# First loads of a fused encoder step: two weight halves on ScalarE's DMA queue, first rows of x in thirds

## The chip, the cores and the metric

One Trainium2 chip, all 8 of its cores. Each core runs the same program on its own 128 positions of the prompt and one of the eight decode rows. The metric is the device time of the slowest core in microseconds (us), as the median of several executions; lower is better.

## What is computed

One inference step of an encoder layer. This is the part that the first 40 us of the kernel work on:

```python
proj = x @ w_in                      # x: (T, 1024); columns of w_in: FoX q/k/v | forget logits | GLA q/k/v | gates
qa, ka, va, fa, qb, kb, vb, rb, a1, ga, gb = jnp.split(proj, _split_points(), axis=-1)
logf = jax.nn.log_sigmoid((fa + b_fgate).astype(jnp.float32))
oa = fox_mixer(qa, ka, va, logf, past)                     # attention with a forget gate
la = jax.nn.log_sigmoid((a1 @ w_a2 + b_a2).astype(jnp.float32)) / GLA_TAU
ob, S_fin = gla_mixer(qb..., kb..., vb..., la..., gla_S0)  # gated linear attention
...
x1 = layer_norm(ALPHA * x + merged @ w_o, ...)             # then ConvFFN, a second norm, a third one
```

## The kernel before

**Tiles.** x is kept transposed: its 1024 features are 8 "rows" k = 0..7, each a tile of 128 partitions x 1042 positions (896 of the past, 146 own ones). A weight chunk is 128 output columns of a matrix: 8 blocks of 128x128, one for each row k, 512 KB in all. PE (TensorE) walks through 228 chunks in an order written down once, in a list PLAN, which all engines follow.

**hi and lo.** For the chunks that decide the keys and values of the past, every fp32 product is made of three fp32r matmuls (`split_mm`, L543 to L545): w_hi by x_hi, w_hi by x_lo, w_lo by x_hi. x_hi (`xph`, in the profile `xp_hi_r`) is x rounded by ScalarE (ACT, L1035), and x_lo (`xpl`, `xp_lo_r`) is x minus x_hi by VectorE (DVE, L1294). The weights are treated in the same way (`ring_hi_r`, `ring_lo_r`). The 1042 columns are cut in three pieces (THIRDS: 348, 348, 346), one PSUM bank each, so that a chunk needs 9 matmuls for each row k.

**The first two chunks.** Two key chunks, h = 0 and h = 1, are made together (`first_two`). Their weights come in halves (512 columns, that is rows k = 0..3, then k = 4..7; `load_half`, `split_half`). Until now all loads are issued by SyncE (SP) in one queue: row 0 of x, first half of chunk 0, row 1 of x, first half of chunk 1, row 2, the forget weights, row 3, and so on. ACT and DVE follow PLAN: `xin` k (round and subtract row k) and then `split0` k (round and subtract a half). PE takes rows 0 and 1 for h = 0, then rows 0 and 1 for h = 1, and from row 2 on both chunks for each row. After row 3 come the first small products for the forget logits (L564).

**Before that** PE multiplies a tile of ones WAKE times (`wake`, L582), each of which is two passes in the trace.

**Semaphores.** s_xh and s_xl count the rounded and the subtracted tiles of x; s_w0h and s_w0l those of the four halves. PE waits for s_xl and s_w0l before the nine matmuls of a chunk and row (`first_keys`).

Of the kernel before, what the change touches and what calls it, by code (L numbers as in the profile page):

```python
# [26 lines left out]
D = 1024  # L27
KT = D // P
# [23 lines left out]
XC = NP + W  # L52
FA = 32
LOW = (32, 64, 96)
THIRDS = ((0, 348), (348, 696), (696, XC))
# [45 lines left out]
NPG = NPL + 2  # L101
CHUNKS = NPG + KT

WAKE = 5
LATE = 16
DN_ORDER = [(o, k) for ks in (range(LATE), range(LATE, NC_FF)) for o in range(2) for k in ks]
DN_ORDER += [(o, k) for o in range(2, KT) for k in range(NC_FF)]
# [35 lines left out]
def build(nc, wts, wfa, xnat, xall, xown, pown, params, padm, clf, ck, cv, s0,  # L143
          o_y, o_k, o_v, o_f, o_st, o_ss, o_cv):
    ctx = ExitStack()
    with ctx:
# [80 lines left out]
        ring = at("ring", SLOTS, D)  # L227
# [6 lines left out]
        xph, xpl = rounded("xp_hi", KT, XC), rounded("xp_lo", KT, XC)  # L234
# [97 lines left out]
        def step(name, *args):  # L332
            PLAN.append((name, *args))

        for k in range(KT):
            step("xin", k)
            if k < 2:
                step("split0", k, 0)
            if k in (3, 4):
                step("split0", k - 3, 1)  # L340
        step("split", 2)
# [186 lines left out]
        def _(pe):  # L528
# [12 lines left out]
            def split_mm(out, w, l, x, y, first, last):  # L541

                mm(out, w, x, start=first, stop=False)  # L543
                mm(out, w, y, start=False, stop=False)  # L544
                return mm(out, l, x, start=False, stop=last)  # L545
# [13 lines left out]
            def small_logits(o, g, half):  # L559
# [5 lines left out]
                if half == 1:  # L565
                    ins.then_inc(filled("fa", g), 1)

            def first_keys(o, h, k):

                pe.wait_ge(s_xl, k + 1)  # L570
                pe.wait_ge(s_w0l, 1 + h + (k >= 4) * 2)
                w, l = [a.rearrange("p (k c) -> p k c", k=KT) for a in (ring_h[h], ring_l[h])]
                for g, (c0, c1) in enumerate(THIRDS):
                    ins = split_mm(o[g][:, 0:c1 - c0], w[:, k, :], l[:, k, :], xph[:, k, c0:c1], xpl[:, k, c0:c1], k == 0, k == KT - 1)
                    if k == KT - 1:
                        done(NKB + h, ins, "kb", h, g)
# [7 lines left out]
            def first_two():  # L584

                wake()
                o = [[take(pe, "kb", h, g) for g in range(3)] for h in range(2)]
                of = [take(pe, "fa", g) for g in range(2)]
                for h in range(2):
                    for k in range(2):  # L590
                        first_keys(o[h], h, k)
                for k in range(2, KT):
                    for h in range(2):
                        first_keys(o[h], h, k)
                    if k == 3:
                        pe.wait_ge(s_wfa, 16)
                        for g in range(2):
                            small_logits(of[g], g, 0)
                for g in range(2):
                    small_logits(of[g], g, 1)  # L600
                of.append(take(pe, "fa", 2))
                for half in range(2):
                    small_logits(of[2], 2, half)
# [421 lines left out]
        def _(act):  # L1025
# [8 lines left out]
            def copy(out, in_, scale=1.0):  # L1034
                return act.activation(out, in_, ACT.Copy, scale=scale)  # L1035
# [136 lines left out]
            def ffn(c):  # L1172
                if c < NC_FF:
                    act.wait_ge(s_cvd, 2 * c + 2)
                    y = yc[:, 2 * (c % 2) + 1, :]
                    act.activation(y, y, ACT.Gelu_apprx_tanh).then_inc(s_gel, 1)  # L1176

            for s, *a in PLAN:
                if s == "split":
                    split(*a)  # L1180
                elif s == "split0":
                    split_half(*a)
                elif s == "xin":
                    k = a[0]
                    act.wait_ge(s_xi[k], 16)
                    copy(xph[:, k, :], xpr[k]).then_inc(s_xh, 1)
                elif s == "both":
                    both(*a)
                elif s == "first":
# [91 lines left out]
        def _(dve):  # L1281
# [11 lines left out]
            def minus(out, a, hi):  # L1293
                return dve.tensor_tensor(out, a, hi.bitcast(F32), ALU.subtract)  # L1294
# [344 lines left out]
            def gate(j):  # L1639
# [3 lines left out]
                if j == KT - 1:  # L1643
                    gate_apply(j)

            for s, *a in PLAN:
                if s == "split":
                    split(*a)
                elif s == "split0":
                    split_half(*a)  # L1650
                elif s == "xin":
                    k = a[0]
                    dve.wait_ge(s_xh, k + 1)
                    minus(xpl[:, k, :], xpr[k], xph[:, k, :]).then_inc(s_xl, 1)
                elif s == "fsum":
                    forget_logits()
                elif s == "forget":
                    forget()
                elif s == "biasT":
                    dve.tensor_copy(bias, product(dve, "bias")[:, 0:TILES * H_A].rearrange("p (t h) -> p t h", h=H_A)).then_inc(drained("bias"), 1)  # L1660
                    o = product(dve, "biasS")
                    dve.tensor_copy(biasS[:, 0:PAST], o[:, 0:PAST])
                    dve.tensor_tensor(biasS[:, PAST:KS], o[:, PAST:KS], const(C_MASKS, DEC_T), ALU.add).then_inc(drained("biasS"), 1)
                elif s == "dec1":
                    dec1(*a)
                elif s == "dec2":
                    dec2(*a)
                elif s == "KT":
                    o = product(dve, "KT", a[0])
                    dve.wait_ge(s_kth, a[0] + 1)  # L1670
                    minus(ktl[:, a[0], :], o, kth[:, a[0], :]).then_inc(drained("KT", a[0]), 1)
                elif s == "decO":
                    own_decay()
                elif s == "FS":
                    fox_scores(2 * a[0])
                    fox_scores(2 * a[0] + 1)
                elif s == "FM":
                    fox_max(*a)
                elif s == "FB":
                    fox_shift(*a)  # L1680
                elif s == "FX":
                    fox_sums(*a)
                elif s == "FP":
                    fox_out(*a)
                elif s == "SS":
                    sample_scores()
                elif s == "SQ":
                    sample_queries()
                elif s == "SX":
                    sample_probs()  # L1690
                elif s == "SP":
                    sample_out()
                elif s == "lvA":
                    level_log(*a)
                elif s == "lvB":
                    level_scale(*a)
                elif s == "lvC":
                    level(*a)
                elif s == "Shalo":
                    for g in range(2):  # L1700
                        state("Sh", g, S_lo, S_p, 2)
                elif s == "states":
                    if a[0] < 2:
                        state("Sm", a[0], S_f, S_lo, 1)
                    else:
                        state("Ss", a[0] - 2, s0t, s0t, 0)
                elif s == "ogate":
                    square_sums()
                    gate_out()
                elif s == "oscale":  # L1710
                    scale_out()
                elif s == "ao":
                    j = a[1]
                    if j == 0:
                        dve.wait_ge(s_act_r, 2)
                    o = product(dve, "ao", j)[:, 0:2 * W].rearrange("p (a c) -> p a c", a=2)
                    dve.tensor_tensor(m[:, 2 * j:2 * j + 2, :], o, gA[:, 2 * j:2 * j + 2, :], ALU.mult).then_inc(drained("ao", j), 1)
                elif s == "bo":
                    bo(*a)
                elif s == "wo":  # L1720
                    wo(*a)
                elif s == "lnc":
                    norm_centre(*a)
                elif s == "lnq" and a[0] == 2:
                    rest_mean()
                elif s == "lnq":
                    square_pair(a[0], KT // 2 - 2)
                    square_pair(a[0], KT // 2 - 1)
                elif s == "lnx":
                    norm_out(*a)  # L1730
                elif s == "up":
                    up(*a)
                elif s == "ffn":
                    ffn(*a)
                elif s == "dn":
                    down(*a)
                elif s == "gate":
                    gate(*a)
# [88 lines left out]
        def _(sp):  # L1827
# [14 lines left out]
            def load_half(h, half):  # L1842
                c = slice(half * D // 2, (half + 1) * D // 2)
                sp.dma_start(ring[:, h, c], wts[h][:, c]).then_inc(s_w0[2 * half + h], 16)

            for k in range(KT):
                sp.dma_start(xpr[k], xall[:, k, :]).then_inc(s_xi[k], 16)
                if k < 2:
                    load_half(k, 0)
                if k in (3, 4):  # L1850
                    load_half(k - 3, 1)
                if k == 2:
                    sp.dma_start(wfat, wfa).then_inc(s_wfa, 16)
# [151 lines left out]
```

## Time and profile before

| what | value |
|---|---|
| median of 3 runs | 568.41 us (566.92 to 568.47) |
| profiled execution, its own time | 568.04 us |
| its span, slowest core (core 3) | 565.8 us |
| spans of all cores | 560.8 to 565.8 us |
| busy: PE, DVE, ACT, POOL | 98%, 44%, 35%, 8% of the span |
| DMA | 92.65 MB, mean 164 GB/s |

The span goes from the first to the last instruction of a core; the profiled execution's own time holds 2.2 us besides. PE is busy nearly all the time. Busy matmuls overlap in the records: one of 348 columns lasts 0.32 us and the next starts 0.16 us after it.

### The profile page before, as it was taken

The numbers are of one execution on the slowest core, as the hardware profiler recorded it, in microseconds if no ns is written. First come the engines' busy times: TensorE is split into PE (matmuls) and PEld (weight loads), VectorE is DVE, ScalarE is ACT, GpSimd is POOL, SyncE is SP. The second block draws the span as 40 slices with busy tenths as digits, with TensorE's granted clock in tenths as the row PEclk, the third lists the DMA queues.
The fourth block names the chain that finished last, engine by engine and source line by source line (L and its number), as shares of the span: only waits on it lengthen the run. The fifth ranks groups of instructions, "written<-read, shape, count | busy, mean of one in ns | idle before, by whom it ended". The sixth has DMA issues, their size and how long they took to land.

```text
span 565.8 us, 10109 instructions; the slowest of 8 cores (560.8 to 565.8 us)
## 1 busy us (share of the span) xinstructions
PE 552.3 (98%) x4123; PEld 528.5 (93%) x4123; DVE 248.7 (44%) x610; ACT 197.0 (35%) x396; POOL 47.1 (8%) x140
## 2 busy tenths in 40 slices
PE   7999999999999999999999999999999999999992
PEld 4989999999999888999999999999999999999992
DVE  3612524350017566544844305323686666500375
ACT  4543568861157453323342424001400000000454
POOL 0000000000001011000000000001233333210001
PEclk9999999999999999999998999999999999999997
DMA  8961111121135323552753534888588999898741
GB/s 229 306 198 37 38 39 39 41 71 38 37 112 169 98 71 111 153 173 93 224 154 113 180 115 149 265 263 253 164 264 246 302 284 290 253 290 266 237 139 42
DMA packets 26301, 92.65 MB, mean 164 GB/s; under 512 B 2936, under 2 KB 3848, under 8 KB 26128
## 3 DMA queue, kind: packets, MB, share of 16 engines
q1 hardware_dynamic: 26256, 92.01, 52.6%
q8 instruction: 33, 0.54, 0.4%
q14 instruction: 12, 0.10, 0.1%
HBM read 89.66 MB, written 2.34 MB: 163 GB/s over the span
## 4 chain that ended last, share of the span: by engine, by line
PE 96%; DMA 1%; DVE 1%; ACT 1%; SPq 0%; issue 0%; ACTq 0%; DVEq 0%
PE ps L556 41%; PE ps L543 11%; PE ps L545 10%; PE ps L544 10%; PE ps L924 8%; PE ps L687 3%; PE ps L701 1%; PE ps L767 1%; PE ps L724 1%; DMA x_raw_raw<-xall 1%; PE ps L808 1%; PE ps L826 1%; PE ps L650 1%; PE ps L564 1%; PE ps L755 1%; PE ps L658 1%
## 5 line engine op out<-in xcount | busy, mean ns | idle before, releaser
L556 PE MATMUL ps<-sb 128*128 128x146 f32 (+1 forms) x1824 | 236.8, 289 | 0.0
L556 PEld LDWEIGHTS ps<-sb 128*128 128x128 f32 x1824 | 231.3, 190 | 1.4 <-issue 0.7
L1035 ACT ACTIVATE sb<-ps 128x146 f32<-128x146 f32 (+5 forms) x135 | 48.2, 385 | 145.8 <-PE ps L545 82.2
L543 PE MATMUL ps<-xp_hi_r,ring_hi_r 128*128 128x348 f32 (+1 forms) x288 | 93.7, 325 | 1.5 <-DVE xp_lo_r L1294 0.8
L544 PE MATMUL ps<-xp_lo_r,ring_hi_r 128*128 128x348 f32 (+1 forms) x288 | 92.7, 322 | 0.0
L545 PE MATMUL ps<-xp_hi_r,ring_lo_r 128*128 128x348 f32 (+1 forms) x288 | 92.7, 322 | 0.0
L1291 DVE SCALAR_TENSOR_TENSOR sb<-sb 128x146 f32<-128x146 f32 (+2 forms) x178 | 59.8, 389 | 42.3 <-ACT sb L1041 39.2
L543 PEld LDWEIGHTS ps<-xp_hi_r,ring_hi_r 128*128 128x128 f32 x288 | 54.3, 188 | 4.2 <-DVE xp_lo_r L1294 3.2
L544 PEld LDWEIGHTS ps<-xp_lo_r,ring_hi_r 128*128 128x128 f32 x288 | 54.4, 189 | 0.1
L545 PEld LDWEIGHTS ps<-xp_hi_r,ring_lo_r 128*128 128x128 f32 x288 | 54.3, 188 | 0.0
L924 PE MATMUL ps<-sb 128*128 128x146 f32 x352 | 44.0, 287 | 0.0
L924 PEld LDWEIGHTS ps<-sb 128*128 128x128 f32 x352 | 43.9, 189 | 0.0
L1176 ACT ACTIVATE sb<-sb 128x146 f32<-128x146 f32 x22 | 7.2, 325 | 78.9 <-DVE sb L1291 78.9
L1291 DVE SCALAR_TENSOR_TENSOR sb<-sb,ps 128x146 f32<-128x146 f32 (+1 forms) x28 | 10.1, 378 | 49.1 <-PE ps L924 35.9
L1162 ACT ACTIVATE sb<-sb 128x146 f32<-128x146 f32 x8 | 3.3, 417 | 79.2 <-DVE sb L1544 79.2
L1294 DVE TENSOR_TENSOR ring_lo_r<-sb,ring_hi_r 128x1024 fp32r<-128x1024 f32 (+2 forms) x22 | 23.2, 1071 | 13.9 <-ACT ring_hi_r L1035 13.8
L543 PE MATMUL ps<-kt_hi_r,ring_hi_r 128*128 128x512 f32 x56 | 22.7, 405 | 0.0
L1779 POOL TENSOR_SCALAR sb<-sb 128x146 f32<-128x146 f32 x44 | 20.4, 473 | 26.5 <-DVE sb L1610 26.3
L1294 DVE TENSOR_TENSOR kt_lo_r<-ps,kt_hi_r 128x512 fp32r<-128x512 f32 x7 | 4.4, 681 | 40.4 <-ACT kt_hi_r L1035 40.4
L544 PE MATMUL ps<-kt_lo_r,ring_hi_r 128*128 128x512 f32 x56 | 22.1, 395 | 0.0
L545 PE MATMUL ps<-kt_hi_r,ring_lo_r 128*128 128x512 f32 x56 | 22.1, 395 | 0.0
L1035 ACT ACTIVATE ring_hi_r<-sb 128x1024 fp32r<-128x1024 f32 (+2 forms) x22 | 20.7, 945 | 1.4 <-DMA sb<-xnat 0.8
(183 smaller groups left out, 553.9 us busy)
## 6 DMA issues: line engine op xcount, KB each, us to landing
sb<-wts SPq DMA_DIRECT2D x146, 512.0 KB, 4.7
x_raw_raw<-xall SPq DMA_DIRECT2D x8, 521.0 KB, 10.7
sb<-xnat SPq DMA_DIRECT2D x8, 448.0 KB, 3.5
sb<-params SPq DMA_DIRECT2D x1, 1597.5 KB, 21.1
sb<-wts SPq DMA_DIRECT2D x4, 256.0 KB, 8.6
sb<-xown SPq DMA_DIRECT2D x1, 584.0 KB, 22.1
o_y<-sb SPq DMA_DIRECT2D x4, 146.0 KB
sb<-ck SPq DMA_DIRECT2D x1, 512.0 KB, 7.6
```

Source lines behind the costliest of these rows:

```text
L543: mm(out, w, x, start=first, stop=False)
L544: mm(out, w, y, start=False, stop=False)
L545: return mm(out, l, x, start=False, stop=last)
L556: ins = mm(out, w[:, k0 + k, :], x[:, k, :], start=(k == 0), stop=(k == nk - 1))
L564: ins = mm(o[r:r + FA, 0:c1 - c0], wfat[:, k, :], xpr[k][:, c0:c1], start=(half == 0), stop=(half == 1))
L687: ins = mm(o[:, 0:P], gt[:, k, h], w[:, k, :], start=(k == 0), stop=(k == KT - 1))
L924: ins = mm(dn_bank[out][:, 0:W], w[:, i, :], h_all[:, k, :], start=(k == 0), stop=(k == NC_FF - 1))
L1035: return act.activation(out, in_, ACT.Copy, scale=scale)
L1176: act.activation(y, y, ACT.Gelu_apprx_tanh).then_inc(s_gel, 1)
L1291: return dve.scalar_tensor_tensor(out=out, in0=in0, scalar=scalar, in1=in1, op0=op0, op1=op1)
L1294: return dve.tensor_tensor(out, a, hi.bitcast(F32), ALU.subtract)
L1779: pool.tensor_scalar(y[:, a, :], u[:, a, 0:W], tap(0, a, c), tap(3, a, c), ALU.mult, ALU.add).then_inc(s_cv0, 1)
```

## The change

The first halves of chunks 0 and 1 are issued by ScalarE, ahead of its other work, and SyncE's queue begins with rows 0, 1 and 2 of x. For rows 0 and 1 the weight half is rounded and subtracted ahead of the row, and the row is rounded and subtracted in three pieces, for each of which PE waits on its own. PE takes both chunks for row 0, then both for row 1. WAKE goes from 5 to 3.

```diff
-WAKE = 5
+WAKE = 3
...
         for k in range(KT):
-            step("xin", k)
             if k < 2:
                 step("split0", k, 0)
+                for third in THIRDS:
+                    step("xin", k, slice(*third))
+            else:
+                step("xin", k, slice(0, XC))
             if k in (3, 4):
                 step("split0", k - 3, 1)
...
+            def pieces(k):
+                return 3 * min(k + 1, 2) + max(k - 1, 0)
+
             def first_keys(o, h, k):
-                pe.wait_ge(s_xl, k + 1)
+                if k > 1:
+                    pe.wait_ge(s_xl, pieces(k))
                 pe.wait_ge(s_w0l, 1 + h + (k >= 4) * 2)
...
                 for g, (c0, c1) in enumerate(THIRDS):
+                    if k < 2:
+                        pe.wait_ge(s_xl, 3 * k + g + 1)
...
-                for h in range(2):
-                    for k in range(2):
-                        first_keys(o[h], h, k)
-                for k in range(2, KT):
+                for k in range(KT):
                     for h in range(2):
                         first_keys(o[h], h, k)
...
+            for h in range(2):
+                act.dma_start(ring[:, h, 0:D // 2], wts[h][:, 0:D // 2]).then_inc(s_w0[h], 16)
...
                 elif s == "xin":
-                    k = a[0]
+                    k, c = a
                     act.wait_ge(s_xi[k], 16)
-                    copy(xph[:, k, :], xpr[k]).then_inc(s_xh, 1)
+                    copy(xph[:, k, c], xpr[k][:, c]).then_inc(s_xh, 1)
...
+            pieces = 0
...
-                    k = a[0]
-                    dve.wait_ge(s_xh, k + 1)
-                    minus(xpl[:, k, :], xpr[k], xph[:, k, :]).then_inc(s_xl, 1)
+                    k, c = a
+                    pieces += 1
+                    dve.wait_ge(s_xh, pieces)
+                    minus(xpl[:, k, c], xpr[k][:, c], xph[:, k, c]).then_inc(s_xl, 1)
...
             for k in range(KT):
                 sp.dma_start(xpr[k], xall[:, k, :]).then_inc(s_xi[k], 16)
-                if k < 2:
-                    load_half(k, 0)
```

ACT's first instructions before: the table load, then row and half by turns (`x_past_in` are the rows of x as they land, `first_weights_in` the halves).

```order
L1035 ACT_TABLE_LOAD
L1035 ACTIVATE xp_hi_r_57<-x_raw0_raw_59 128x1042 [waits x_past_in0]
L1035 ACTIVATE ring_hi0_r_49<-sb 128x512 [waits first_weights_in0]
L1035 ACTIVATE xp_hi_r_57<-x_raw0_raw_59 128x1042 [waits x_past_in1]
L1035 ACTIVATE ring_hi1_r_50<-sb 128x512 [waits first_weights_in1]
L1035 ACTIVATE xp_hi_r_57<-x_raw0_raw_59 128x1042 [waits x_past_in2]
```

ACT's first instructions now:

```order
L1185 DMA sb<-wts 128x512 x2
L1041 ACT_TABLE_LOAD
L1041 ACTIVATE ring_hi0_r_49<-sb 128x512 [waits first_weights_in0]
L1041 ACTIVATE xp_hi_r_57<-x_raw0_raw_59 128x348 [waits x_past_in0] x2
L1041 ACTIVATE xp_hi_r_57<-x_raw0_raw_59 128x346 [waits x_past_in0]
L1041 ACTIVATE ring_hi1_r_50<-sb 128x512 [waits first_weights_in1]
L1041 ACTIVATE xp_hi_r_57<-x_raw0_raw_59 128x348 [waits x_past_in1] x2
L1041 ACTIVATE xp_hi_r_57<-x_raw0_raw_59 128x346 [waits x_past_in1]
L1041 ACTIVATE xp_hi_r_57<-x_raw0_raw_59 128x1042 [waits x_past_in2]
```

Two DMA issues now stand ahead of the table load; each half comes ahead of its row, so row 1 stands behind the half of chunk 1. DVE's order is the same, with the subtraction in the place of the rounding.

PE before, from the last wake products to the start of h = 0, row 1:

```order
L582 MATMUL ps<-sb 128x512 x4
L543 MATMUL ps<-xp_hi_r_57,ring_hi0_r_49 128x348 [waits first_weights_lo_ready,x_lo_ready]
L544 MATMUL ps<-xp_lo_r_58,ring_hi0_r_49 128x348
L545 MATMUL ps<-xp_hi_r_57,ring_lo0_r_52 128x348
L543 MATMUL ps<-xp_hi_r_57,ring_hi0_r_49 128x348
L544 MATMUL ps<-xp_lo_r_58,ring_hi0_r_49 128x348
L545 MATMUL ps<-xp_hi_r_57,ring_lo0_r_52 128x348
L543 MATMUL ps<-xp_hi_r_57,ring_hi0_r_49 128x346
L544 MATMUL ps<-xp_lo_r_58,ring_hi0_r_49 128x346
L545 MATMUL ps<-xp_hi_r_57,ring_lo0_r_52 128x346
L543 MATMUL ps<-xp_hi_r_57,ring_hi0_r_49 128x348 [waits first_weights_lo_ready,x_lo_ready]
```

PE now, the same place:

```order
L591 MATMUL ps<-sb 128x512 x2
L546 MATMUL ps<-xp_hi_r_57,ring_hi0_r_49 128x348 [waits x_lo_ready,first_weights_lo_ready]
L547 MATMUL ps<-xp_lo_r_58,ring_hi0_r_49 128x348
L548 MATMUL ps<-xp_hi_r_57,ring_lo0_r_52 128x348
L546 MATMUL ps<-xp_hi_r_57,ring_hi0_r_49 128x348 [waits x_lo_ready]
L547 MATMUL ps<-xp_lo_r_58,ring_hi0_r_49 128x348
L548 MATMUL ps<-xp_hi_r_57,ring_lo0_r_52 128x348
L546 MATMUL ps<-xp_hi_r_57,ring_hi0_r_49 128x346 [waits x_lo_ready]
L547 MATMUL ps<-xp_lo_r_58,ring_hi0_r_49 128x346
L548 MATMUL ps<-xp_hi_r_57,ring_lo0_r_52 128x346
L546 MATMUL ps<-xp_hi_r_57,ring_hi1_r_50 128x348 [waits x_lo_ready,first_weights_lo_ready]
```

Each third has its own wait, and behind the nine matmuls of row 0 stands row 0 of chunk 1 (`ring_hi1`) where row 1 of chunk 0 stood.

## Rows read from the trace of the kernel before

**Rows 1.** The page, part 4: the chain that ended last, by engine
```profile
PE 96%; DMA 1%; DVE 1%; ACT 1%; SPq 0%; issue 0%; ACTq 0%; DVEq 0%
```

**Rows 2.** Waits of PE in the whole span, core 3: us, times, longest
```profile
PE ps L543 <- DVE xp_lo_r L1294: 0.8, 1, 0.8
PE ps L543 <- DVE ring_lo_r L1294: 0.7, 1, 0.7
```

**Rows 3.** Core 3 in order of time: start us, us, instruction [idle before <-releaser]
```profile
5.94 1.07 ACT L1035 ACTIVATE xp_hi_r<-x_raw_raw 128x1042 fp32r<-128x1042 f32 x1 [3.92 <-DMA x_raw_raw<-xall]
...
7.05 1.24 DVE L1294 TENSOR_TENSOR xp_lo_r<-x_raw_raw,xp_hi_r 128x1042 fp32r<-128x1042 f32 x1 [5.65 <-ACT xp_hi_r L1035]
7.19 0.63 ACT L1035 ACTIVATE ring_hi_r<-sb 128x512 fp32r<-128x512 f32 x1 [0.17 <-DMA sb<-wts]
...
8.21 0.68 DVE L1294 TENSOR_TENSOR ring_lo_r<-sb,ring_hi_r 128x512 fp32r<-128x512 f32 x1
...
9.04 0.40 PE L543 MATMUL ps<-xp_hi_r,ring_hi_r 128*128 128x348 f32 x1 [0.73 <-DVE ring_lo_r L1294]
9.08 1.08 ACT L1035 ACTIVATE xp_hi_r<-x_raw_raw 128x1042 fp32r<-128x1042 f32 x1 [1.26 <-DMA x_raw_raw<-xall]
...
10.06 0.61 ACT L1035 ACTIVATE ring_hi_r<-sb 128x512 fp32r<-128x512 f32 x1
...
10.19 1.25 DVE L1294 TENSOR_TENSOR xp_lo_r<-x_raw_raw,xp_hi_r 128x1042 fp32r<-128x1042 f32 x1 [1.29 <-ACT xp_hi_r L1035]
...
11.49 0.43 PE L543 MATMUL ps<-xp_hi_r,ring_hi_r 128*128 128x348 f32 x1 [0.79 <-DVE xp_lo_r L1294]
```

**Rows 4.** The chain in order of time, core 3: one matmul's step
```profile
12.23 0.16 PE ps L543
```

**Rows 5.** Stretches of core 3: engines' busy us, granted clock, DMA share, GB/s
```profile
2.00:3.00 1.00, 1.00 (x2) 0.34 (x1) 0.00 (x0) 0.02 (x1) 0.00 (x0) 1.00 0.73 133
9.00:10.00 1.00, 0.96 (x6) 0.99 (x7) 0.00 (x0) 0.92 (x1) 0.00 (x0) 1.00 0.97 288
```

**Rows 6.** Core 5 in order of time: row 1, first half of chunk 1
```profile
7.71 1.07 ACT L1035 ACTIVATE xp_hi_r<-x_raw_raw 128x1042 fp32r<-128x1042 f32 x1 [1.59 <-DMA x_raw_raw<-xall]
...
9.07 0.63 ACT L1035 ACTIVATE ring_hi_r<-sb 128x512 fp32r<-128x512 f32 x1 [0.29 <-DMA sb<-wts]
```

**Rows 7.** Core 3 in order of time: the wake matmuls, ten passes
```profile
1.46 6.86 PE L582 MATMUL ps<-sb 128*128 128x512 f32 x10 [1.46 <-DVE sb L1306]
```

**Rows 8.** Core 7, weight loads of the wake passes in order of time
```profile
5.03 0.29 PEld L582 LDWEIGHTS ps<-sb 128*128 128x128 f32 x1 [0.52 <-issue]
5.57 0.19 PEld L582 LDWEIGHTS ps<-sb 128*128 128x128 f32 x1 [0.24 <-issue]
6.00 0.19 PEld L582 LDWEIGHTS ps<-sb 128*128 128x128 f32 x1 [0.24 <-issue]
```

**Rows 9.** Core 1 in order of time: loads of the wake, half of chunk 0, row 1
```profile
5.88 0.34 PEld L582 LDWEIGHTS ps<-sb 128*128 128x128 f32 x1 [0.52 <-issue]
...
6.74 0.34 PEld L582 LDWEIGHTS ps<-sb 128*128 128x128 f32 x1 [0.52 <-issue]
...
7.30 0.63 ACT L1035 ACTIVATE ring_hi_r<-sb 128x512 fp32r<-128x512 f32 x1 [0.39 <-DMA sb<-wts]
...
7.42 0.19 PEld L582 LDWEIGHTS ps<-sb 128*128 128x128 f32 x1 [0.35 <-issue]
...
11.53 0.43 PE L543 MATMUL ps<-xp_hi_r,ring_hi_r 128*128 128x348 f32 x1 [0.93 <-DVE xp_lo_r L1294]
```

**Rows 10.** Core 2, a late weight load of the wake
```profile
7.59 0.24 PEld L582 LDWEIGHTS ps<-sb 128*128 128x128 f32 x1 [0.52 <-issue]
```

**Rows 11.** Core 3 in order of time: second half of chunk 1, subtracted
```profile
20.20 0.68 DVE L1294 TENSOR_TENSOR ring_lo_r<-sb,ring_hi_r 128x512 fp32r<-128x512 f32 x1
```

**Rows 12.** The chain, core 3: row 4 of the first chunks begins
```profile
23.12 0.35 PE ps L543
```

**Rows 13.** Spans and mean granted clock, core 1
```profile
core 1: 564.0 us, clock 0.994
```

## The prediction

> **What bounds the kernel.** I read the chain first: 96% of it is PE [rows 1]. The waits say where the rest is. After its wake PE waits for a tensor at two places of the whole span that matter, both on L543, 0.7 and 0.8 us [rows 2]. From then on it never waits for data again by more than a fraction of a microsecond, so whatever the change does to the start of PE's steady work is passed on, one for one, to the end of that core. The order of time shows the two places on core 3, the slowest. Row 0 is rounded from 5.94 and subtracted, then the half of chunk 0 from 7.19 and 8.21, and PE starts at 9.04; PE does row 0 of chunk 0 and stops until row 1, which ACT could begin only at 9.08 as it landed, is ready at 11.49 [rows 3].
>
> A matmul of 348 columns takes a step of 0.16 us [rows 4], so nine take 1.44. I measure everything by an **origin**: the moment from which PE would have to run without a pause to be where it is. Before, it is set by row 1: 11.49 - 1.44 = 10.05 us on core 3. (The start itself at 9.04 is not what binds.) After, it is the largest of: S0, the first matmul; S1 - 1.44, with S1 the first of chunk 1; and S2 - 2.88, with S2 the first of row 1, since 18 matmuls then stand ahead of it.
>
> **Step 1, the work on ACT and DVE.** The rounding of 1042 columns takes 1.07 us and of 512 takes 0.63; the subtraction 1.25 and 0.68 [rows 3]. On the line through these, 348 columns take about 0.48 and 0.50. Instructions behind each other start about 0.1 us before the end of the one ahead (9.08 to 10.06 is 0.98 for a length of 1.08). If row 0 and its half are both there at T, the half is rounded until T + 0.63, the first third until T + 1.0; DVE subtracts the half until T + 1.34 and the third until T + 1.76; with the 0.05 to 0.15 us from DVE's end to PE's start, S0 = T + 1.9. The further thirds come every 0.42 us, and PE takes 0.48 for one, so they never stop it. A half that lands at T1 gives S1 = T1 + 0.63 + 0.04 + 0.68 + 0.05 = T1 + 1.4. Row 1, landing together with it, has a first third ready at T1 + 1.8. The four more instructions on each of ACT and DVE cost 0.1 to 0.2 us for a row and are in these sums.
>
> **Step 2, the transfers.** No byte is saved; the question is how the two queues share the 16 DMA engines, which are full at that time: share 0.97, 288 GB/s from 9 to 10 us [rows 5]. No row of before has two queues, so I bound it.
> One end: the queues take turns row by row. A row of x has 4.1 KB, a row of a half 2 KB, as many of each, so row 0 and the half of chunk 0 end together, when the second of them ended before, T = 7.19 on core 3; and row 1 and the half of chunk 1 end together when the latter ended before, T1. On core 3 that was at 10.06 at the latest (ACT took it then without a wait) [rows 3], and on core 5, where ACT did wait for it, 1.36 us behind row 1 [rows 6]; 256 KB at 288 GB/s are 0.9 us. So T1 = 10.0. Then S0 = 9.1, S1 - 1.44 = 9.96, S2 - 2.88 = 8.9: chunk 1's half, not row 1, becomes what binds, and the origin moves from 10.05 to 9.96. The gain is 0.1 us: the same bytes must be there as before.
> The other end: the halves go first or by equal bytes, so that row 0 and both halves are there after 1033 KB, between 7.19 (777 KB) and 9.08 (1298 KB), about 8.1. The half of chunk 0 is then already split, S0 = 8.1 + 0.48 + 0.50 + 0.1 = 9.2, S1 - 1.44 = 9.2, gain 0.9 us.
> I take -0.3, nearer the first end.
>
> The Trainium skill ("DMA: Bandwidth & Descriptors", section "Issuing engines are not separate DMA queues") says that transfers issued by different engines run on the same 16 DMA engines and interleave, and that a second issuing engine saves only issue time. By that rule alone the origin would move by the 0.1 us of the first end. No row of before has two queues, so the trace cannot agree or disagree yet.
>
> **Step 3, the wake.** WAKE = 3 makes six passes instead of ten. On core 1 two weight loads stood 0.86 us apart (5.88 and 6.74), on core 7 after the change of pace 0.43 (5.57 and 6.00) [rows 8, 9]: the lower and the upper of the clock's two levels, 1.2 and 2.4 GHz, though the column of granted clock reads 1.00 throughout [rows 5]. The wake begins at 1.46 [rows 7]. The rise came on core 7 before 5.57, on core 1 after 6.74, and on core 2 not before 7.59, whose load came after the same long pause of 0.52 us [rows 8, 9, 10], that is 4 to 6.3 us after the wake began, while ones were still being multiplied on every core. Six passes at the lower level end at 1.46 + 6 x 0.86 = 6.6. So on cores 1 and 2, and on core 6, whose loads look like core 1's, PE would now have gone idle before the clock rose; and all the others would be idle from 6.6 or earlier to about 9, where the wake now lasted to 8.3 on core 3 (1.46 + 6.86).
> What that costs has no row here. From below: nothing, if the clock rises or stays without work. From above: the real matmuls start at the lower level and need as long as the wake did, 4 to 6.3 us, half of which is lost: 2.0 to 3.2 us. On core 1: T = 7.30, S0 = 9.2, origin 11.2 to 12.4 against 11.53 - 1.44 = 10.1 before: 1.1 to 2.3 us later, a span of 565.1 to 566.3 where it was 564.0 [rows 9, 13]. Step 2's gain is inside this, as PE then meets its inputs late anyway. On core 3, if the late rise falls to it: 9.1 + 2.0 to 3.2 = 11.1 to 12.3, against 10.05, 1.1 to 2.3 us, a span of 566.9 to 568.1. The time is that of the slowest of eight cores, three of eight were late in this execution, and which they are may change: I take a chance of about a half that a core near the top pays something, and so +0.8 us on the slowest.
>
> The Trainium skill ("TensorE: Matmul & The Clock Gate", Part 1) says that the throttled state is the default and that activity releases it. That speaks for the upper bound; the rows agree in that the pace doubled only after 4 us of passes. By that rule the late cores pay 2.0 to 3.2 us as worked out above.
>
> **Step 4, what is hidden.** Two DMA issues ahead of ACT's table load cost about 0.8 us of ACT before its first input lands at 5.94: ACT idled 3.92 us there [rows 3]. Without that cover they would cost their 0.8. SyncE's queue gets to rows 2 to 7 two issues earlier, but the bytes ahead are the same. Could an earlier origin run into the next input? The tightest is row 4 with the second half of chunk 1: it is subtracted at 20.88 and used from 23.12 on [rows 11, 12]; 2.2 us to spare.
>
> **Sum.** 568.04 is the profiled execution's own time, 565.8 of it the span: -0.3 (transfers) + 0.8 (clock) = +0.5, so 568.5; the median of the runs shown is 0.4 higher than this execution, so 568.9 us. A change below 0.3%, 1.7 us, can't be told from none.
>
> **Rivals.**
> - The clock, full price (slower). One of the slowest cores starts at the lower level and keeps it as long as the longest wake did: +2.3 us, or a little more if a clock that was up falls in the 2.5 us pause: 570.7. For it: three cores would have gone idle too early. Against: the slowest core of before was not among them. It decides from 1.7 us on the slowest core. 0.2.
> - Nothing to see: row-by-row sharing, and no core near the top pays: 568.3. 0.2.
> - The halves land early and the clock holds: -0.9, 567.5. 0.15. For it: a queue of their own. Against: the engines are full.
> - Two queues fill the slow start as well: from 2 to 3 us only 133 GB/s moved against 288 later [rows 5]; if 155 GB/s more moved for 2 us, 0.31 MB would be there 1.0 us sooner, on top of the rival before: -1.9, 566.5. 0.1. Against: the DMA share was 0.73 already.
> - My forecast, a part of the clock's price on one of the slower cores: 568.9. 0.35.
>
> Faster by over 0.3%: the fourth, and a little of the third, 0.12. Slower: the first, and a little of the forecast, 0.22. Same: 0.66. The range of 8 in 10 goes from between the third and the fourth, 566.9, to the clock's full price, 570.6.
>
> **What would show it.** In the trace after: the half of chunk 0 and row 0 land within 0.3 us of each other (row by row), or the halves a microsecond ahead; PE's first L546 at about 9.1 on core 3; a wait of up to 0.8 us at the first `ring_hi1` matmul and none at row 1; loads of real weights 0.29 us apart instead of 0.16 on two to four cores, until 11 to 15 us. I would be wrong if the rate of the first transfers changed with two queues, if the clock did not care for the pause, or if it cared so much that all eight cores paid.

## The result, and the profile after

The changed kernel takes 570.20 us (median of 10 runs) against 568.28 us for the kernel before (10 runs): a ratio of 1.0028, 95% interval 1.0014 to 1.0041, or 0.8 to 2.3 us more. That is inside the range I gave and just under the 0.3% that I called the least that can be told; the interval does not hold 1. Executions in which one die is clocked down for most of their length (two of the ten here, one of the ten of the kernel before, and all of three kernels below, which have no ratio) are left out of the ratios.

The page after, on core 3, the slowest again:

```profile
span 567.3 us, 10109 instructions; the slowest of 8 cores (564.3 to 567.3 us)
...
q10 hardware_dynamic: 288, 0.52, 0.3%
...
PE 93%; DMA 3%; DVE 2%; ACT 1%; issue 0%; POOL 0%; ACTq 0%; DVEq 0%; POOLq 0%
```

The second queue (q10) carries the two halves, 0.52 MB. The chain now begins with a transfer of weights where it began with one of x. The waits of PE on core 3 (us, times, longest), to be held against [rows 2]:

```profile
PE ps L546 <- DVE xp_lo_r L1302: 2.6, 1, 2.6
PE ps L591 <- DVE sb L1314: 1.5, 1, 1.5
PE ps L559 <- DMA sb<-wts: 0.8, 1, 0.8
PE ps L884 <- POOL sb L1812: 0.3, 1, 0.3
```

The 0.7 and 0.8 us of before are one wait of 2.6 us between the shorter wake and the first real product. The 1.5 us at L591 stand ahead of the wake, as they did before (1.46 us [rows 7]). The wait of 0.8 us for a weight chunk at about 445 us looks like chance: no other core has it after the change, and in seven of the other kernels, with one queue as with two, one or two cores wait 0.1 to 0.8 us between 440 and 468 us. The last row, 0.3 us at L884, is new on every core; I come back to it. The start of core 3 in order of time, which answers to [rows 3]:

```profile
4.18 0.34 PEld L591 LDWEIGHTS ps<-sb 128*128 128x128 f32 x1 [0.52 <-issue]
...
5.03 0.34 PEld L591 LDWEIGHTS ps<-sb 128*128 128x128 f32 x1 [0.52 <-issue]
...
7.23 0.63 ACT L1041 ACTIVATE ring_hi_r<-sb 128x512 fp32r<-128x512 f32 x1 [4.28 <-DMA sb<-wts]
7.76 1.24 ACT L1041 ACTIVATE xp_hi_r<-x_raw_raw 128x348 fp32r<-128x348 f32 x3
7.89 0.69 DVE L1302 TENSOR_TENSOR ring_lo_r<-sb,ring_hi_r 128x512 fp32r<-128x512 f32 x1 [6.49 <-ACT ring_hi_r L1041]
8.50 1.38 DVE L1302 TENSOR_TENSOR xp_lo_r<-x_raw_raw,xp_hi_r 128x348 fp32r<-128x348 f32 x3
...
9.16 0.40 PE L546 MATMUL ps<-xp_hi_r,ring_hi_r 128*128 128x348 f32 x1 [2.58 <-DVE xp_lo_r L1302]
...
9.40 0.39 PE L547 MATMUL ps<-xp_lo_r,ring_hi_r 128*128 128x348 f32 x1
...
9.59 0.49 PE L548 MATMUL ps<-xp_hi_r,ring_lo_r 128*128 128x348 f32 x1
...
9.88 0.49 PE L546 MATMUL ps<-xp_hi_r,ring_hi_r 128*128 128x348 f32 x1
...
10.17 0.49 PE L547 MATMUL ps<-xp_lo_r,ring_hi_r 128*128 128x348 f32 x1
...
10.22 0.63 ACT L1041 ACTIVATE ring_hi_r<-sb 128x512 fp32r<-128x512 f32 x1 [1.22 <-DMA sb<-wts]
...
11.63 0.66 PE L546 MATMUL ps<-xp_hi_r,ring_hi_r 128*128 128x348 f32 x1
```

PE starts no earlier than before (9.16, where it was 9.04), though it now waits for a third of row 0 only. Its first steps are 0.24 and 0.19 us (before the change 0.24 and 0.15); then its products step by 0.29 us (9.59 to 9.88, 9.88 to 10.17) where they stepped by 0.16 [rows 4]. The half of chunk 1 lands at 10.22, and PE starts with it at 11.63. The stretches of core 3 show why the step is wide; the third number from the end of a line is the granted clock:

```profile
9.00:10.00 1.00, 0.84 (x4) 0.87 (x5) 0.87 (x3) 0.01 (x1) 0.00 (x0) 0.75 0.99 337
10.00:11.00 1.00, 1.00 (x5) 1.00 (x4) 0.12 (x1) 0.78 (x2) 0.00 (x0) 0.50 0.94 321
11.00:12.00 1.00, 1.00 (x4) 0.74 (x4) 1.00 (x3) 1.00 (x4) 0.00 (x0) 0.50 1.03 364
12.00:13.00 1.00, 1.00 (x5) 1.00 (x5) 0.87 (x3) 0.97 (x2) 0.00 (x0) 0.54 0.96 317
13.00:14.00 1.00, 1.00 (x8) 1.00 (x7) 1.00 (x1) 0.20 (x1) 0.00 (x0) 1.00 1.05 219
```

The clock is at its lower level from about 9.5 us (half of the first stretch) to 12.9, while PE works. It read 1.00 from 9 to 10 us before [rows 5]. The two weight loads of the wake at the head of the rows stand 0.85 us apart, the pace of the lower level; they are the last two of the six passes. So on core 3 the passes of the wake started at the lower pace, PE then did nothing from 6.6 to 9.16 us, and its first products ran at the full pace all the same, 0.35 us long.

**A mark to measure by.** The first small product of the forget logits (L564 before, L567 after) stands right behind 72 matmuls of the first chunks. Its start says how late PE is once all that the change touches at the start is over. On core 3:

```profile
L564 PE MATMUL ps<-x_raw_raw,wfa_raw x48: 452/456/481, 21.7 to 36.8; 128*32 128x348 f32 x32, 128*32 128x346 f32 x16
```

before, and after (the two times behind the durations are the first and the last start):

```profile
L567 PE MATMUL ps<-x_raw_raw,wfa_raw x48: 452/456/481, 22.5 to 37.6; 128*32 128x348 f32 x32, 128*32 128x346 f32 x16
```

Over the eight cores the mark goes from 21.44 to 22.37 us on the mean, +0.93. From the mark to a product at 290 us the stretch is the same in both, 268.15 us, and within 0.04 of that in eight other kernels. So the start is passed on one for one at least that far.

### The profile page after: what moved, and what is told of

It reads as the page before. It is cut to its first block, busy times and chain, and to the rows that moved or that the text cites. A ratio compares the mean times of both kernels' runs of the same rounds, so it can differ in the third digit from the quotient of the medians.

```text
span 567.3 us, 10109 instructions; the slowest of 8 cores (564.3 to 567.3 us)
## 1 busy us (share of the span) xinstructions
PE 552.3 (97%) x4119; PEld 529.1 (93%) x4119; DVE 249.1 (44%) x614; ACT 197.1 (35%) x400; POOL 47.0 (8%) x140
## 3 DMA queue, kind: packets, MB, share of 16 engines
HBM read 89.66 MB, written 2.34 MB: 162 GB/s over the span
## 4 chain that ended last, share of the span: by engine, by line
PE 93%; DMA 3%; DVE 2%; ACT 1%; issue 0%; POOL 0%; ACTq 0%; DVEq 0%; POOLq 0%
PE ps L559 38%; PE ps L546 11%; PE ps L548 11%; PE ps L547 10%; PE ps L930 8%; DMA sb<-wts 3%; PE ps L693 3%; PE ps L707 1%; PE ps L730 1%; PE ps L773 1%; PE ps L814 1%; PE ps L832 1%; DVE sb L1299 1%; PE ps L656 1%; PE ps L567 1%; ACT sb L1176 1%
## 5 line engine op out<-in xcount | busy, mean ns | idle before, releaser
L1299 DVE SCALAR_TENSOR_TENSOR sb<-sb,ps 128x146 f32<-128x146 f32 (+1 forms) x28 | 10.1, 379 | 49.1 <-PE ps L930 35.8
```

Of the source, the lines that this page charges most:

```text
L1299: return dve.scalar_tensor_tensor(out=out, in0=in0, scalar=scalar, in1=in1, op0=op0, op1=op1)
```

## The experiments

All times at the mark are means over the eight cores of one profiled execution. The kernels with a few idle instructions added to the one before show what such a mean is worth: 21.27 and 21.73 against 21.44, so 0.2 to 0.3 us is noise from the landing of the loads (in the second of them one core alone, where the half of chunk 1 landed late and PE then paused for 3.06 us and met the lower clock, makes up the 0.3).

| kernel | first weight load of a product, us | mark, us | time at the lower clock, us per core | ratio (interval) |
|---|---|---|---|---|
| before | 8.55 | 21.44 | 0 | 1 |
| after | 8.90 | 22.37 | 3.8 | 1.0028 (1.0014 to 1.0041) |
| after, wake 5 | 8.92 | 21.71 | 0 | 1.0015 (1.0002 to 1.0029) |
| before, wake 3 | 8.36 | 22.21 | 3.4 | 1.0009 (0.9995 to 1.0024) |
| after, wake 5, one queue | 8.73 | 21.17 | 0 | 1.0009 (0.9999 to 1.0018) |
| before, two queues | 9.91 | 22.48 | 0.4 | 1.0022 (1.0010 to 1.0034) |
| as one queue, whole rows | 9.52 | 21.65 | 0.4 | one run |
| both halves ahead of row 1 | 8.56 | 20.33 | 0 | 0.9981 (0.9971 to 0.9991) |
| the same, four idle clears | 8.38 | 20.19 | 0 | 0.9979 (0.9967 to 0.9991) |
| both halves first, wake 3 | 8.44 | 20.89 | 1.7 | no ratio |

**Wake back to 5.**

```diff
-WAKE = 3
+WAKE = 5
```

> The changed kernel with the wake at 5 again, all else as changed. I read the start of the first small product of the forget logits (right behind row 3 of both first chunks), mean over the eight cores: 21.45 us before, 22.4 after. If the short wake is the cause (the granted clock falls to 0.50 after the pause), no stretch at 0.50 is left, the mark is at 21.3 to 21.7 us and the time equals that of before: ratio 0.9985 to 1.0015. If two queues or the thirds cost the time, the mark stays at 22.0 or later and the ratio at 1.002 or more.

The clock stays up and the mark comes back to 21.71, the late end of what I had expected of the clock alone. But the ratio, 1.0015, is at the upper end too, with an interval above 1, so the wake is a part and not all. Core 3 shows in its waits what the clock had covered:

```profile
PE ps L546 <- DVE ring_lo_r L1302: 1.3, 1, 1.3
PE ps L546 <- DVE xp_lo_r L1302: 0.9, 1, 0.9
```

With PE at full pace it stands 1.3 us at the half of chunk 1.

**The wake alone, in the kernel before.**

```diff
-WAKE = 5
+WAKE = 3
```

> The kernel before with the wake at 3 alone. If the short wake is the cause: granted clock 0.50 for some us on most cores after the pause, the mark moves from 21.45 to 22.2 or 22.9 us, ratio 1.002 to 1.004. If the queues or the thirds are: mark 21.4 to 21.6, ratio within 0.001 of 1.

The mark, 22.21, is as expected if the short wake is the cause. Five of the eight cores went down, three did not, and three of the five stayed down twice as long. Core 3, from before the fall to behind the rise:

```profile
9.00:10.00 1.00, 1.00 (x6) 1.00 (x7) 0.00 (x0) 0.80 (x1) 0.00 (x0) 0.81 0.91 264
10.00:11.00 1.00, 1.00 (x5) 0.88 (x4) 0.69 (x1) 0.80 (x2) 0.00 (x0) 0.50 0.98 271
...
13.00:14.00 1.00, 1.00 (x8) 1.00 (x7) 0.83 (x1) 0.13 (x1) 0.00 (x0) 0.99 0.98 260
```

The time missed my bound: 1.0009, where I had expected 1.002 to 1.004. The interval, -0.3 to 1.4 us, holds no change as well as the 0.77 us of the mark (22.21 against 21.44). Over 11 runs the mean span of all cores is 564.6 us against 564.5, so the fall may cost less in most executions than in the profiled one; only one execution has a trace, and this stays open.

**One queue, the rest of the change kept (wake 5).**

```diff
-            for h in range(2):
-                act.dma_start(ring[:, h, 0:D // 2], wts[h][:, 0:D // 2]).then_inc(s_w0[h], 16)
...
                 sp.dma_start(xpr[k], xall[:, k, :]).then_inc(s_xi[k], 16)
+                if k < 2:
+                    load_half(k, 0)
```

> The changed kernel with the wake at 5 and with the halves back on SyncE's queue, each behind its row; thirds and order of PE as changed. If the queues take turns row by row, the half of chunk 1 lands no later here than with two queues (about 0.2 us earlier), so the mark is at 21.1 to 21.5 us, 0 to 0.3 us ahead of the kernel with two queues and the same wake. If two queues bring bytes sooner, it is 0.3 us or more later than that one.

Without the second queue ACT takes the half of chunk 1 at 9.49 us on the mean core instead of 10.05, and the mark is 0.54 us earlier, 21.17. I had expected 0 to 0.3 us: the sign is as said, the size larger. ACT's rows on core 7, with two queues (wake 5),

```profile
6.70 0.63 ACT L1041 ACTIVATE ring_hi_r<-sb 128x512 fp32r<-128x512 f32 x1 [3.75 <-DMA sb<-wts]
...
9.74 0.63 ACT L1041 ACTIVATE ring_hi_r<-sb 128x512 fp32r<-128x512 f32 x1 [1.26 <-DMA sb<-wts]
```

and with one:

```profile
5.68 0.63 ACT L1041 ACTIVATE ring_hi_r<-sb 128x512 fp32r<-128x512 f32 x1 [3.67 <-DMA sb<-wts]
...
9.16 0.63 ACT L1041 ACTIVATE ring_hi_r<-sb 128x512 fp32r<-128x512 f32 x1 [1.71 <-DMA sb<-wts]
```

From core to core these times differ by up to 2.3 us, but the mean landings of the kernels differ by the number of queues: row 0 lands at 5.2 to 5.5 us in six profiled executions with one queue in the old order and at 6.8 in three with two, its half at 6.4 to 6.7 and 7.0, row 1 at 8.6 to 8.9 and 9.6 to 9.7, and its half at 9.4 to 9.8 and 10.0 to 10.1. The packets of the trace show why even the last of the four comes later. Two queues do not fill the slow start: by 6 us the mean core had received 0.97 MB with one queue and 0.91 with two (both with the wake at 5 and the rest of the change), by 10 us 2.09 MB with either. And when the half of chunk 1 landed, 1.92 MB had come with one queue and 2.09 with two: SyncE's queue had gone further into what follows row 1 while the half was still under way.

**The two queues alone, in the kernel before.**

```diff
+            for h in range(2):
+                act.dma_start(ring[:, h, 0:D // 2], wts[h][:, 0:D // 2]).then_inc(s_w0[h], 16)
...
-                if k < 2:
-                    load_half(k, 0)
```

> The kernel before with nothing but the two halves on ScalarE's queue; whole rows, old order of ACT, DVE and PE, wake 5. If the queues take turns row by row, rows 0 and 1 land when their halves do, about 1 us later than before (7.2 and 10.0 to 10.2 us on the average core instead of 5.5 and 8.7): the start of row 1 on PE moves from 11.2 to 12.3 us on the mean core, the mark to 22.3 to 22.7 us, ratio 1.0015 to 1.0025. If the second queue is free capacity, row 1 lands as before and the mark stays within 0.2 us of 21.45.

Mark (22.48) and ratio are as expected of queues that take turns. ACT can begin row 0 at 6.84 us on the mean core where it was 5.41, row 1 at 9.67 where it was 8.77. Both are about 0.4 us ahead of the figures I gave, and row 1 does not land together with its half, which comes 0.5 us behind it (9.65 and 10.13), so the turns are not exact. On core 3, ACT's rows:

```profile
6.36 1.07 ACT L1035 ACTIVATE xp_hi_r<-x_raw_raw 128x1042 fp32r<-128x1042 f32 x1 [3.41 <-DMA x_raw_raw<-xall]
7.34 0.61 ACT L1035 ACTIVATE ring_hi_r<-sb 128x512 fp32r<-128x512 f32 x1
9.09 1.08 ACT L1035 ACTIVATE xp_hi_r<-x_raw_raw 128x1042 fp32r<-128x1042 f32 x1 [1.14 <-DMA x_raw_raw<-xall]
10.42 0.63 ACT L1035 ACTIVATE ring_hi_r<-sb 128x512 fp32r<-128x512 f32 x1 [0.26 <-DMA sb<-wts]
```

ACT began row 0 at 5.94 before [rows 3]. This edit alone costs nearly as much as the whole change.

**No thirds.** One queue, wake 5 and PE's new order; the rows whole:

```diff
-                for third in THIRDS:
-                    step("xin", k, slice(*third))
-            else:
-                step("xin", k, slice(0, XC))
+            step("xin", k, slice(0, XC))
...
-                return 3 * min(k + 1, 2) + max(k - 1, 0)
+                return k + 1
...
-                    if k < 2:
-                        pe.wait_ge(s_xl, 3 * k + g + 1)
```

> The kernel with one queue, wake 5 and PE's new order, but rows 0 and 1 rounded and subtracted whole (no thirds): what is left of the change is that a half is split ahead of its row and that PE takes both chunks for row 0. If the thirds bring the 0.3 us that the kernel with one queue was ahead at the mark (21.17 us against 21.44 before), the mark is at 21.4 to 21.9 us here. If PE's order brings it, 21.1 to 21.3. DVE and ACT have as many instructions here as before: if the extra 0.36 us between the second norm and the first sum of the third (from the first product of the down projection to the first gate norm product, 67.71 us against 67.37) comes from four more instructions on an engine, it is gone here.

The first product is 0.8 us later (9.52), the mark only 0.5, and most of that is one core, where PE started at 10.8 us and then met the lower clock (mark at 24.0); without this core the mean mark is 21.3. So thirds start PE sooner, but I can't say that they bring anything at the mark. The 0.36 us near the end are gone here, as expected.

**The 0.36 us near the end.** The stretch from the first product of the down projection to the first product of the last norm that follows the gates (L924 to L888 before) takes 67.34 to 67.36 us before and 67.72 to 67.74 after, on all cores alike. Two kernels add four idle instructions to the kernel before:

```diff
             dve.memset(warm, 1.0).then_inc(s_ones, 1)
+            for i in range(4):
+                dve.memset(mt.rearrange("p a b -> p (a b)")[:, i:i + 1], 0.0)
```

> The kernel before with four clears of one column each on VectorE right after its first instruction, in idle time; they do no work of the kernel. If the 0.36 us near the end are a question of where an instruction stands in VectorE's stream, they appear here (67.7 us instead of 67.37 for that stretch); the mark stays at 21.4 within 0.3 us. If they come from the changed code itself or from ScalarE, the stretch stays at 67.37.

```diff
+            act.wait_ge(s_ones, 1)
+            for i in range(4):
+                copy(mt[:, i, 0:1], warm[:, i:i + 1])
```

> The kernel before with four copies of one column each on ScalarE ahead of its first row, in idle time; they do no work of the kernel. If the 0.36 us near the end come from the place of instructions in ScalarE's stream, they appear here; if from VectorE's, the stretch stays at 67.37 us. The mark stays at 21.4 within 0.3 us.

On DVE they bring it (67.71), on ACT they don't (67.35). The place, on core 3: a DVE instruction that needs ACT's first gate starts 0.55 us after that one's start in the kernel before,

```profile
541.76 0.72 ACT L1277 ACTIVATE sb<-sb 128x146 f32<-128x146 f32 x2
542.31 0.31 DVE L1635 TENSOR_TENSOR sb<-sb 128x146 f32<-128x146 f32 x1 [1.78 <-ACT sb L1277]
```

and 0.90 us after it with the four clears 540 us earlier:

```profile
540.55 0.72 ACT L1277 ACTIVATE sb<-sb 128x146 f32<-128x146 f32 x2
541.45 0.31 DVE L1637 TENSOR_TENSOR sb<-sb 128x146 f32<-128x146 f32 x1 [2.12 <-ACT sb L1277]
```

No packet of the instruction queue (q8 of the page) is under way at that moment on core 3: none from 537 to 548.9 us before, none from 533.6 to 547.8 with the clears. What the DVE waits for is not shown.

**Both halves ahead of row 1, one queue, wake 5.** PE's new order wants the half of chunk 1 before row 1, but every kernel so far loads it last or together with row 1. The edit to the kernel with one queue:

```diff
-                if k < 2:
-                    load_half(k, 0)
+                if k == 0:
+                    load_half(0, 0)
+                    load_half(1, 0)
```

> The changed kernel with wake 5 and one queue on SyncE in the order row 0, half of chunk 0, half of chunk 1, row 1. PE's new order needs the half of chunk 1 before row 1, and with one queue it is there after 1033 KB instead of 1554: it lands near 8.1 us on the mean core instead of 9.5, row 1 near 9.6. If the landing of that half binds, as I say, PE's pause of 0.9 us ahead of it goes away, the mark falls from 21.17 to 20.3 to 20.6 us, 0.9 to 1.1 ahead of before, and the time is 567.3 to 568.2, ratio 0.9975 to 0.9995. If row 1 binds in its place, the mark stays at 21.0 or later and the ratio at 1.000 or more.

It does what was said: mark 20.33, ratio 0.9981 with an interval below 1, 566.95 us against 568.36. Core 3:

```profile
6.34 0.63 ACT L1041 ACTIVATE ring_hi_r<-sb 128x512 fp32r<-128x512 f32 x1 [4.33 <-DMA sb<-wts]
6.88 1.24 ACT L1041 ACTIVATE xp_hi_r<-x_raw_raw 128x348 fp32r<-128x348 f32 x3
8.02 0.61 ACT L1041 ACTIVATE ring_hi_r<-sb 128x512 fp32r<-128x512 f32 x1
...
8.27 0.40 PE L546 MATMUL ps<-xp_hi_r,ring_hi_r 128*128 128x348 f32 x1 [0.20 <-DVE xp_lo_r L1300]
...
9.14 1.26 ACT L1041 ACTIVATE xp_hi_r<-x_raw_raw 128x348 fp32r<-128x348 f32 x3 [0.51 <-DMA x_raw_raw<-xall]
```

ACT takes the half of chunk 1 at 8.02 without a wait (on the mean core it had landed at 7.4, where I had said 8.1), row 1 follows at 9.14, and PE has no pause longer than 0.3 us between its first product and the mark, on any core.

**Three more of this kernel** have no ratio. I read their first 20 us on all cores, where the clock's column holds 1.00 and 0.50 alone, and the stretch near the end on cores 4 to 7.

```diff
+            for i in range(4):
+                dve.memset(mt.rearrange("p a b -> p (a b)")[:, i:i + 1], 0.0)
```

> The kernel with both halves ahead of row 1 on one queue (wake 5) and four clears of one column each on VectorE in its first idle time, which do no work. The thirds put four instructions more on VectorE and cost 0.36 us between the down projection and the gate norm; with four more the place moves again. If it is a matter of where certain instructions stand in the stream, the stretch is back at 67.35 us and the time 0.3 to 0.4 us lower than without the clears, near 566.6 (ratio 0.997 to 0.998). If every shift costs the same, it stays at 67.7.

```diff
-WAKE = 5
+WAKE = 3
```

> The kernel with both halves ahead of row 1 on one queue, but with the wake at 3. Nothing else makes PE wait in its first products here, so the price of the short wake stands alone: the granted clock falls to 0.50 for 3.4 us on most cores after the pause of 1.5 to 2.5 us, which costs up to 1.7 us a core; the mark goes from 20.33 to 21.6 to 22.0 us, ratio to before 1.000 to 1.0015 instead of 0.998. If the clock did not care for the pause, the mark stays within 0.2 us of 20.33.

And with `range(8)` in the first of these edits:

> As the kernel with four clears, with eight of them (twelve instructions more on VectorE than before). The stretch from the down projection to the gate norm shows 67.35 or 67.7 us, which says how wide the bad place is; no other change, mark at 20.3 within 0.3 us.

With four clears and with eight the marks are 20.27 and 20.11, as expected, and the stretch is back at 67.3 to 67.4 on cores 4 to 7: the bad place is met with four more instructions on DVE and not with none, eight or twelve. With the wake at 3 the first product starts as before, but on four cores of eight the clock falls, and each of them needs 1.4 to 1.6 us more from its first product to the mark than the other four (13.0 to 13.2 us against 11.7); the mean mark is 20.89, 0.56 later than with the wake at 5, where I had expected 1.3 or more: the price per core is as said, but half of the cores paid and not most. Core 5 of it:

```profile
9.00:10.00 1.00, 1.00 (x6) 1.00 (x7) 1.00 (x3) 0.24 (x1) 0.00 (x0) 0.82 0.93 329
10.00:11.00 1.00, 1.00 (x6) 1.00 (x5) 0.19 (x1) 0.30 (x1) 0.00 (x0) 0.50 1.01 373
...
13.00:14.00 1.00, 1.00 (x8) 1.00 (x8) 0.91 (x1) 0.06 (x1) 0.00 (x0) 0.97 0.96 263
```

**The clears again**:

> The kernel with both halves ahead of row 1 on one queue, wake 5, and four idle clears on VectorE, on another chip. On undisturbed cores the stretch from the down projection to the gate norm was 67.35 us with the clears and 67.7 without. So all eight cores show 67.3 to 67.4 here, and the time is 0.3 to 0.4 us under that of the same kernel without clears (ratio to before 0.9981): ratio 0.9970 to 0.9978, about 566.6 us.

All eight cores show 67.3 to 67.4 us. The time does not: 567.21 us, ratio 0.9979, where 0.9970 to 0.9978 was expected and the kernel without clears had 0.9981. The 0.36 us are real in the stretch and too small to show between two medians of 11 runs.

## Where the prediction held and where it failed

- **The origin as a measure.** Held as far as it was followed: a later start is passed on unchanged for 268 us. It is not the whole account, as I had it: the place near the end is outside of it.
- **Step 1, S0 = T + 1.9.** Held: 7.23 to 9.16 on core 3 is 1.93. But the four more instructions on DVE were priced for the first rows only. Their 0.36 us near the end was in no term.
- **Step 2, the transfers.** The mechanism held in part. On core 3 row 0 landed at 7.01 us and its half at 7.20 (7.19 foretold), and the half of chunk 1 became the limit, 0.26 us behind row 1. The term had the wrong sign: I took -0.3 us; with the wake at 5 the change stands +0.27 us at the mark (21.71 against 21.44), and with one queue in the place of two -0.27. What failed is the sentence that the same bytes must be there as before. With two queues 0.17 MB more of other loads had come when the half of chunk 1 landed, which at the 0.3 MB per us of that time is the 0.5 us by which it came later on the mean core (on core 3 at 10.20 instead of 9.90). The rule of the Trainium skill ("DMA: Bandwidth & Descriptors", "Issuing engines are not separate DMA queues") agrees with the trace: the queues interleaved, and none of the four transfers came sooner than on one queue; the engines were full (share 0.94 to 1.03 from 9 to 13 us on core 3).
- **Step 3, the wake.** That a short wake costs clock held; the way I had it did not. I had put it down to cores whose clock would not have risen by the end of the wake. On seven of eight cores the weight loads of the wake stood 0.85 us apart to the last, yet on four of them, core 3 among them, PE began its real work at the full pace and the clock fell 0.3 to 1.2 us later. So there it had risen in the last pass or in the idle time behind it, without the further work that I had counted, and fell because of the pause, which I had named only beside a rival. It fell on all eight cores, which I had given as a sign of being wrong. They spent 3.4 us at the lower level, core 6 twice that; the wide steps cost 1.2 to 2.6 us a core (each 0.13 us over the usual 0.16), where I had 2.0 to 3.2 for the late ones, and 0.66 of it is left at the mean mark, because part of it covers the wait for the half of chunk 1. That the +0.8 us I took is near 0.66 is luck: it was half a chance that one slow core ends about 1.7 us later, while seven of eight cores lost 1.2 to 1.5 us in their steps and got part of it back from the wait that it covers. The Trainium skill ("TensorE: Matmul & The Clock Gate", Part 1) has activity release the throttle; the trace agrees where the clock comes back, on core 3 at 12.9 us while PE works; just where it rose at the end of the wake is not shown.
- **Step 4, what is hidden.** The two issues on ACT cost nothing: it still idled 4.28 us ahead of its first input. No later input of the first chunks became late.
- **The sum.** I had +0.5 and 568.9 us; measured 570.2, and +1.6 by the ratio. At the mark: +0.66 wake, +0.54 second queue, -0.27 thirds and order, together +0.93, and +0.36 near the end, 1.29 us. The ratio's interval, 0.8 to 2.3 us, holds that. The time lies in my range because the range was wide: of the terms one had the wrong sign, one the right size for a wrong reason, and one was missing. It is nearest to the rival of the clock's full price, 570.7, but that is not what happened either, as 0.9 of the 1.29 us came from elsewhere, against -0.27. The 1.5 us by which core 3's span grew are another sum, of that execution: 0.7 at the mark, 0.36 near the end and 0.8 for the wait at 445 us, less what a higher clock in its last 65 us gave back (0.96 on the mean, 0.95 before).

The sizes belong to the kernel in which they were taken. The short wake costs 0.66 us at the mark in the changed kernel, 0.77 in the kernel before and 0.56 with both halves first; the second queue costs 0.54 in the changed kernel and 1.04 in the kernel before, where row 1 is what PE waits for and becomes ready 0.9 us later.

What stays open: the share of the thirds against that of PE's order in the -0.27, which is no larger than the noise of the mark; and what a DVE instruction waits for in its extra 0.36 us.

## What to carry to other kernels

Here a second queue brought no more bytes by 6 or 10 us: it changed which transfers share the engines, and the ones that the chain needs first ended later. Put the loads of one queue in the order in which the new order of the work wants them. With one queue and the wake at 5 that alone moved the mark by 0.84 us and the ratio from 1.0009 to 0.9981; all three edits together turned a loss of 0.3% into a gain of 0.2%. Let a wake last until the first real product can start: six passes left pauses of over 2 us on most cores here, and the clock that fell behind them cost 0.6 to 0.8 us at the mean mark.

## What the runs showed of the hardware

- A pause of 2.2 to 3.0 us between the wake and the first product brought the clock to 0.50 on all eight cores of one execution, on four of them 0.3 to 1.2 us after PE had begun again at full pace. In the kernel before with the wake at 3 the five cores that fell had paused for 2.19 to 3.23 us, the three that did not for 1.17, 1.39 and 1.65. In the kernel with both halves first and the wake at 3 the four cores that fell had paused for 2.06, 2.22, 2.34 and 2.84 us, the four that did not for 0.60, 1.18, 1.42 and 1.95.
- With ten passes such a pause was rare. Five cores paused for 2.05 to 2.40 us and did not fall; those that paused for 2.42 (two queues alone) and 3.36 us (whole rows) did. The pause is thus enough without a short wake, but whether six passes make it worse, these few cores do not show.
- The granted clock reads 1.00 during the first wake passes, though they run at the pace of the lower level (weight loads 0.85 us apart, 0.43 later); the column says nothing of the clock there.
- Four instructions more on DVE at the start lengthen a hand-over from ACT to DVE 540 us later by 0.35 us, and with it the stretch near the end on every core of five kernels; eight or twelve don't, and four on ACT don't.
- At 299 to 310 us some cores fall to the lower level as well, whatever the kernel. After the change seven of eight did, each with this row or one like it:

```profile
299.00:310.00 11.00, 11.00 (x76) 10.37 (x75) 3.10 (x12) 1.73 (x6) 0.00 (x0) 0.84 0.29 98
```

  Before it was three of eight in the one profiled execution, and four to seven in the others of this study. A core that falls once there is 1.7 us later at 320 us (298.71 us behind its mark where the others are at 297.05). A span of one execution thus carries more than a microsecond of chance a core, which is why the mark and the ratio, not the spans, decide here.
